# Value weights through SyncE's queue, early block copies on ScalarE, and a shorter arithmetic order for the last block

**Trace summary.** One profiled execution on the slowest core, in us unless ns is written; L12 is line 12 of the kernel. 1 busy time (PEld: TensorE's weight loads), 2 busy tenths in 40 slices (PEclk: granted clock), 3 DMA queues, 4 the chain that ended last, 5 costly groups with the idle time before them and its releaser, 6 DMA issues.

```text
span 781.3 us, 16077 instructions; the slowest of 8 cores (776.8 to 781.3 us)
## 1 busy us (share of the span) xinstructions
PE 751.3 (96%) x5724; PEld 395.4 (51%) x5724; DVE 370.2 (47%) x833; ACT 439.4 (56%) x807; POOL 130.0 (17%) x159
## 2 busy tenths in 40 slices
PE   4799999999999999999999999999999999999996
PEld 1354444455565555556655666556444444444442
DVE  2665555221745638457565654656532222222435
ACT  2345554477777777767877778677322222222443
POOL 1100000100100101002010100001232333222563
PEclk9999999999999999999999999999999999999998
DMA  8959893721000001001010101001592222100686
GB/s 175 251 166 239 198 204 77 124 36 29 15 2 2 15 16 29 2 2 29 3 27 1 29 2 29 1 2 29 121 189 42 41 42 37 31 15 1 200 310 245
DMA packets 42080, 58.71 MB, mean 75 GB/s; under 512 B 25969, under 2 KB 26353, under 8 KB 41746
## 3 DMA queue, kind: packets, MB, share of 16 engines
q1 hardware_dynamic: 33794, 40.11, 18.6%
q0 software_dynamic: 8064, 17.31, 14.0%
q10 hardware_dynamic: 144, 0.26, 0.1%
HBM read 60.81 MB, written 8.39 MB: 89 GB/s over the span
## 4 chain that ended last, share of the span: by engine, by line
PE 92%; DVE 2%; DMA 2%; issue 2%; ACT 1%; POOL 0%; DVEq 0%; ACTq 0%; POOLq 0%; SPq 0%
PE psum L1077 15%; PE psum L1036 15%; PE psum L1121 14%; PE psum L969 10%; PE psum L1016 10%; PE psum L960 7%; PE psum L1155 7%; PE psum L1138 7%; PE psum L1060 4%; DMA arena<-w_wide 2%; ACT arena L1212 1%; DVE arena L1361 1%; PE psum L1072 0%; PE psum L948 0%; DVE arena L1295 0%
## 5 line engine op out<-in xcount | busy, mean ns | idle before, releaser
L1197 ACT ACTIVATE arena<-psum 128x256 bf16<-128x256 f32 (+2 forms) x504 | 280.4, 647 | 83.4 <-PE psum L1016 58.6
L1036 PE MATMUL psum<-arena 128*128 128x130 bf16 x2176 | 150.4, 221 | 0.9 <-DVE arena L1420 0.8
L1036 PEld LDWEIGHTS psum<-arena 128*128 128x128 bf16 x2176 | 129.6, 98 | 32.2 <-issue 19.1
L1077 PE MATMUL psum<-arena 128*128 128x512 bf16 x512 | 135.1, 381 | 3.8 <-DVE arena L1361 2.5
L1121 PE MATMUL psum<-arena 128*128 128x512 bf16 x512 | 115.9, 379 | 0.0
L1233 ACT ACTIVATE arena<-psum,arena 128x512 f32<-128x512 f32 x64 | 44.0, 687 | 120.4 <-PE psum L1121 120.4
L1016 PE MATMUL psum<-arena 64*128 64x512 bf16 (+3 forms) x640 | 96.4, 351 | 1.2 <-ACT arena L1188 0.8
L1506 DVE SCALAR_TENSOR_TENSOR arena<-arena,psum 128x512 f32<-128x512 f32 x64 | 43.7, 687 | 112.0 <-PE psum L1138 112.0
L969 PE MATMUL psum<-arena 128*128 128x512 bf16 x384 | 91.2, 380 | 0.7 <-DVE arena L1361 0.7
L1121 PEld LDWEIGHTS psum<-arena 128*128 128x128 bf16 x512 | 50.0, 98 | 60.0
L960 PE MATMUL psum<-arena 128*128 128x512 bf16 x256 | 65.6, 402 | 7.9 <-DVE arena L1295 5.5
(11 more groups left out here) (93 smaller groups left out, 611.6 us busy)
## 6 DMA issues: line engine op xcount, KB each, us to landing
arena<-x_perm SPq DMA_DIRECT2D x48, 512.0 KB, 5.9
arena<-w_chunk POOLq DMA_DIRECT2D x42, 256.0 KB, 4.3
out_own<-arena SPq DMA_DIRECT2D x15, 512.0 KB, 3.9
arena<-w_y POOLq DMA_DIRECT2D x8, 256.0 KB, 5.8
arena<-wo_r POOLq DMA_DIRECT2D x1, 2048.0 KB, 21.0
arena<-w_wide POOLq DMA_DIRECT2D x4, 256.0 KB, 11.1
arena<-w_wide POOLq DMA_DIRECT2D x1, 1024.0 KB, 10.3
arena<-gpost SPq DMA_DIRECT2D x1, 512.0 KB, 6.6
```

Of the source, the lines that this page charges most:

```text
L1036: mm = engine.matmul(acc, lhsT=PT[n % NPT][:, 2 * kd + m, cb * 128:(cb + 1) * 128], rhs=V[:, kd * 16 + j, h, :], start=(opened.get(bk) != ...
L1077: mm = engine.matmul(bank(bk), lhsT=ring[w % NR][:, k, :], rhs=hTo[:, k, S_ORDER[t] * 512:(S_ORDER[t] + 1) * 512], start=(k == 0), stop=(k ...
L1197: ins = engine.activation(out=PT[n % NPT][:, a0:a1, c0 * 128:c1 * 128], in_=psum[:, a0:a1, c0 * 128:c1 * 128], func=AF.Exp, bias=bias, sca ...
```

**Timings so far.**

| What | Value |
|---|---|
| Median of 3 runs | 781.79 us (781.41 to 781.86) |
| The profiled execution: its time, and the span of its slowest core | 782.93 us, 781.3 us |
| TensorE matmul busy over the span | 751.3 us (96%) |
| VectorE, ScalarE, GpSimd busy | 370.2, 439.4, 130.0 us |
| TensorE busy in 0 to 40 us / 40 to 60 us / 60 to 80 us | 25.6 / 19.28 / 19.88 us |
| ScalarE's square of a 128x1024 x block, first one at 6.45 us | 1.06 us |
| VectorE's copy of a turned 128x1024 block | 0.69 us |

**Computes.**

```python
def hybrid_layer(x, ...):                         # x (4, 4096, 1024) fp32
    h = rms_norm(x, g_pre)
    proj = h @ w_in                               # 1024 -> 6144 columns
    q, k, v, z_a, cb, cc, cx, z_c, ga, gc = split(proj)
    o = diff_attention(q, k, v, lam, slopes)      # 4 heads, two causal softmax maps each, ALiBi
    o = rms_norm(o, subln_gain) * (1.0 - lam_init)
    y_attn = (o * silu(z_a)) @ w_attn_o
    u = causal_depthwise_conv(cc * cx, conv_w)    # width 3
    y_conv = ((cb * u) * silu(z_c)) @ w_conv_o
    y = sigmoid(ga + b_a) * y_attn + sigmoid(gc + b_c) * y_conv
    return x + rms_norm(y @ w_out, g_post)
```

**Change tried.** The value weights are loaded as fp32 into four buffers in the region of the keys, by SyncE's queue, behind the first x block and ahead of the others; ScalarE rounds each quarter to bf16 (after a first activation that only loads its function table). For blocks 1 to 9 ScalarE copies the turned block out of PSUM, and TensorE transposes block n+1 ahead of the value product of block n from block 1 on. VectorE normalizes three blocks ahead throughout. In the output stage GpSimd adds the residual of the last block but one too. For the last block, the sum of squares of the first half is put into a bias column, and the root takes the second half's sum with that bias.

```diff
@@ SyncE
-            x_load(1)
-            sp.wait_ge(d_wv[0], 16)
-            x_load(2)
-            sp.wait_ge(d_wv[2], 16)
-            x_load(3)
-            for n in range(4, 13):
+            for q in range(4):
+                engine.dma_start(out=wv_in[q], in_=w_wide[0][:, q * 1024:(q + 1) * 1024].rearrange("p (a b) -> p a b", a=2)).then_inc(d_wv[q], 16)
+            for n in range(1, 13):
+                if n >= NX:
+                    turn_block(n - NX)
                 x_load(n)
@@ TensorE
-                    pe.wait_ge(d_wv[kc // 2], 16)
+                    pe.wait_ge(s_wv, kc // 2 + 1)
...
             for n in range(NBLK):
-                if n < EARLY:
+                if n == 0:
                     values(n)
                     transposes(n + 1)
                 else:
@@ ScalarE
-            for n in range(3):
-                statistics(n)
+            act.wait_ge(s_eps, 1)
+            engine.activation(out=sd0[:, 39:40], in_=S_EPSD, func=AF.Square).then_inc(s_warm, 1)
+            statistics(0)
+            for q in range(4):
+                act.wait_ge(d_wv[q], 16)
+                engine.copy(out=wv[q], in_=wv_in[q]).then_inc(s_wv, 1)
+            statistics(1)
+            statistics(2)
             tile = 0
             for n in range(NBLK):
-                if n <= EARLY:
+                if by_act(n + 1):
+                    kd, i = BLOCKS[n + 1]
+                    act.wait_ge(s_turned, stored(n + 1))
+                    dst = hTo[:, :, i * 128:(i + 1) * 128] if kd == 0 else hTp[(i // 4) % 2][:, :, (i % 4) * 128:(i % 4 + 1) * 128]
+                    engine.copy(out=dst, in_=bank_bf16(stored(n + 1) % 2).rearrange("p (a b) -> p a b", a=KC)).then_inc(s_act_ht, 1)
+                if n <= DMA_FROM:
                     statistics(n + 3)
-                if n >= EARLY:
+                if n >= DMA_FROM:
                     statistics(n + 4)
...
-            act.wait_ge(s_tail, 3)
-            out_root(n)
+            act.wait_ge(s_tail, 1)
+            act.wait_ge(s_osq, n + 2)
+            engine.activation(out=sdf[:, n:n + 1], in_=ssf[:, n + 1:n + 2], func=AF.Sqrt, bias=S_HALF, scale=1.0 / D).then_inc(s_oroot, 1)
@@ VectorE
             norm(0)
             store_block(0)
             norm(1)
+            norm(2)
             for n in range(NBLK):
-                if n < EARLY:
+                if n == NBLK - 2:
+                    store_block(n + 1)
+                if BLOCKS[n][0] != 2:
                     store_values(n)
-                    store_block(n + 1)
-                    norm(n + 2)
-                else:
-                    store_block(n + 1)
-                    if n == EARLY:
-                        norm(n + 2)
-                    if BLOCKS[n][0] != 2:
-                        store_values(n)
-                    norm(n + 3)
+                norm(n + 3)
...
-                if n == NB - 2:
-                    ve.wait_ge(s_oscale, n + 1)
-                    ve.wait_ge(s_oadd, n)
-                    ve.wait_ge(d_xres[b], 16 * (n // NOS + 1))
-                    engine.tensor_tensor(out=ostage[b], in0=ostage[b], in1=xres[b], op=ALU.add).then_inc(s_oadd, 1)
...
                 ve.wait_ge(s_osq, n + half + 1)
+                if half == 0:
+                    engine.tensor_scalar(out=S_HALF, in0=ssf[:, n:n + 1], scalar1=1.0 / D, scalar2=4.0 * EPS, op0=ALU.mult,
+                                         op1=ALU.add).then_inc(s_tail, 1)
                 engine.tensor_tensor(out=ostage[b][:, cols], in0=bank(b0 + half), in1=gpost[:, cols], op=ALU.mult).then_inc(s_tail, 1)
-            engine.tensor_tensor(out=ssf[:, n:n + 1], in0=ssf[:, n:n + 1], in1=ssf[:, n + 1:n + 2], op=ALU.add).then_inc(s_tail, 1)
@@ GpSimd
-            for q in range(4):
-                engine.dma_start(out=wv[q], in_=w_wide[0][:, q * 1024:(q + 1) * 1024].rearrange("p (a b) -> p a b", a=2)).then_inc(d_wv[q], 16)
...
-            for n in range(NB - 2):
+            for n in range(NB - 1):
                 b = n % NOS
```

More of the change, by code:

```diff
@@ L28 @@
 NOS = 4
-EARLY = 10
 DMA_FROM = 10
@@ L683, in build_program @@
         grow = reg(kt_off, 4 * K, F32)
+        wv_in = [reg(kt_off + (4 + 4 * q) * K, 4 * K, F32).rearrange("p (a b) -> p a b", a=2) for q in range(4)]
         assert o <= ARENA_BYTES, o
@@ L717, in build_program @@
         S_NLAM = small[:, 8:9]
+        S_HALF = small[:, 9:10]
         S_NEGH = small[:, 12:16]
@@ L756, in build_program @@
         s_gpre = sem("gpre_copied")
+        s_warm = sem("function_table_loaded")
         s_square = sem("block_squared")
@@ L762, in build_program @@
         s_ht = sem("block_stored")
+        s_act_ht = sem("block_stored_by_scalar")
+        s_wv = sem("value_weights_rounded")
         s_vmm = sem("values_summed")
@@ L819, in by_dma, with by_act, wait_stored @@
             return DMA_FROM <= n < NBLK - 1
+        def by_act(n):
+            return 1 <= n < DMA_FROM
         def stored(n):
             return sum(1 for k in range(n + 1) if not by_dma(k))
+        def wait_stored(engine, n):
+            if by_act(n):
+                engine.wait_ge(s_act_ht, n)
+            else:
+                engine.wait_ge(s_ht, 1 if n == 0 else 2)
         def turned(n):
@@ L936, in block_ready @@
                 else:
-                    pe.wait_ge(s_ht, stored(n))
+                    wait_stored(pe, n)
             def transposes(n):
@@ L945, in transposes @@
                 if stored(n) > 2:
-                    pe.wait_ge(s_ht, stored(n) - 2)
+                    wait_stored(pe, [k for k in range(n) if not by_dma(k)][-2])
                 for kc in range(KC):
@@ L1281, in store_block @@
             def store_block(n):
-                if n >= NBLK or by_dma(n):
-                    return
                 kd, i = BLOCKS[n]
[L1285 to L1291, removed]
-                else:
-                    dst = hTh
+                dst = hTh if kd == 2 else hTo[:, :, i * 128:(i + 1) * 128]
                 ve.wait_ge(s_turned, stored(n))
@@ L1534, in vector_program @@
             ve.wait_ge(s_orecip, n + 1)
-            ve.wait_ge(s_tail, 2)
+            ve.wait_ge(s_tail, 3)
             ve.wait_ge(d_xres[b], 16 * (n // NOS + 1))
```

**Estimate beforehand.** The prediction took TensorE to bound the kernel to its end. Its gains, 3.5 (loop waits) + 0.5 (level) + 0.4 (DMA-turned block) + 0.7 (tail) = 5.1 us, took 781.8 to 776.7 us, range 774.5 to 779.7 us.

**After the run.** Change in run time: -0.47%.

The changed kernel takes 778.33 us (median of 5 runs, 777.94 to 778.83) against 781.86 us before (median of 5 runs, 781.41 to 782.77): ratio 0.9953, 95% interval 0.9939 to 0.9968. It is 3.5 us faster, inside the stated range, with 1.6 us less than the 5.1 us of the forecast's sum. The profiled execution took 777.94 us, that of the kernel before 782.93 us: this pair lies 5.0 us apart, 1.5 us more than the medians, so single cores of the two traces show more than the 3.5 us.

A forecast was written before the change was run, and what follows sets the result against it.

The forecast's parts named there:

- Time won ahead of the saturated stretch arrives at the end: TensorE, fifth block's value product at 34.4 us to last output product: 96% busy, so time won before it arrives undiminished.
- The loop's waits go, worth 3.5 us: Loop of product, transposes, VectorE store, product: five waits, 5.5 us; one kept, second block's lateness deducted, 3.5 us left.
- The second block barely moves, because its x lands at about the old time; half a microsecond: Second block's product, now behind the third block's transposes: x at about the old time, lateness costing about half a microsecond.
- TensorE leaves its slow level earlier, 0.5 us: TensorE without gaps may leave its slow level earlier (block's product 3.57 us there, 1.89 us later); 0.5 us counted.
- The wait for the first DMA-turned block may go, 0.4 us: The 0.8 us wait for the first DMA-turned block may go; half counted, 0.4 us.
- The end, 0.7 us: Tail: VectorE's addition and the halves' sum leave the chain, about 1.4 us; later store meets final halves; 0.7 us counted.
- The way to the other side: In-order ScalarE copies wait on later x, 1 us more per copy for nine blocks: 786 us; chance of slower 0.05.

**Why the time came out as it did.**

**The main cause: TensorE now transposes the next block ahead of the current block's value product.** Before, blocks 1 to 9 ran in a loop of transposes, copy out of PSUM and value product, in which TensorE had nothing to do during the copy: 5.5 us in five waits on the slowest core. Put ahead of the product, the transposes let the copy of block n+1 run under the product of block n. With TensorE's old order put back alone, the changed kernel took 784.19 us beside 782.74 us of the kernel before (ratio 1.0021, against 0.9953 with the new order): the order is worth 0.0068 of 782 us, about 5.3 us (by the two intervals an estimated 4.0 to 6.7 us), more than the whole measured gain of 3.5 us. This includes TensorE's clock level, which rose late again on the slowest core. VectorE's normalizing three blocks ahead stayed in that run, so it doesn't remove the waits by itself. The engine that copies is not the cause: with the copies back on VectorE and the new order kept, the kernel took 779.01 us, ratio 0.9955. Nor is it only ScalarE's longer copy that makes the old order slow: with VectorE copying and the weights on the new route in both kernels, the median core starts its first key tile at 36.75 us in the old order and at 32.62 us in the new one (the two also differ in how far ahead VectorE normalizes and in the end).

Point by point, as the forecast had it:

- *"Time won ahead of the saturated stretch arrives at the end": right.* From the first key tile to the last value product the cores of the kernel before take about 108.5 us (one of them 109.55 us), and from that product to the first output product 573.5 us; after the change it is 107.5 and 573.15 us. Nothing was given back later. The last third of a microsecond isn't explained by these runs.
- *"The loop's waits go, worth 3.5 us": right in the mechanism*, by the run with the old order. The forecast's own figures make 3.9 us: 5.5 us less one wait of 1.1 us and half a microsecond of lateness. From the second value product to the first key tile the fastest core before, all of it at the fast level, took 12.8 us; after the change the cores take 9.9 to 10.7 us, of which about 1.0 us is the second product's slow part. By these rows the waits gave about 3.6 us (an estimate), from which the next step's lateness has yet to be taken.
- *"The second block barely moves, because its x lands at about the old time; half a microsecond": this step failed.* The weights as fp32 in SyncE's queue stand ahead of x. The last quarter is rounded at 15.0 to 16.1 us on the slowest core, where the forecast had it landed by about 13 us, and ScalarE begins to square the second x block at 15.8 to 17.25 us on the eight cores, against 12.8 to 14.5 us before. The second block's product starts 2.6 us later on the slowest core (22.85 us against 20.27 us) and 2.8 us later on the median one (22.3 against 19.5 us). With the old route put back it starts at 20.8 us on the median core: about half of the lateness is the route, and the other half stays without it, as the product stands behind the third block's transposes, which wait 0.7 to 2.9 us there for that block's scaling. The route of the weights is a cost: put into the kernel before by itself, it made it 2.7 us slower (784.60 us, ratio 1.0034, interval 1.0024 to 1.0044). Inside the change the cost is smaller and not clear of the noise: with the old route put back, 777.57 us, ratio 0.9938 against 0.9953, overlapping intervals. The first key tile then starts at 31.09 us on the median core instead of 32.62 us.
- *"TensorE leaves its slow level earlier, 0.5 us": true of the slowest cores only, and mis-sized there.* Eight matmuls of 512 columns take 3.57 us at the slow level and 1.89 us at the fast one. Before, the matmuls turned fast between 17.4 and 29.1 us, depending on the core. From the second value product to the first key tile the fastest core took 12.8 us (19.11 to 31.92 us) and the slowest one 16.3 us (20.27 to 36.61 us), with the same instructions and waits of 0.9 to 1.2 us in both: 3.5 us of level alone. After the change every core runs at least part of the second product slow and turns fast with the third, earlier than the slowest core did before and later than the fastest; two cores that had been fast sooner fell back after the new wait for the second block. The first key tile then starts within 32.0 to 33.3 us on all cores, where before it was 31.9 to 36.6 us. As the slowest core is the metric, the slowest core's late rise was part of the time. Additional matmuls in TensorE's early idle time of the kernel before, and nothing else, brought 1.3 us (780.76 us, ratio 0.9983); they let six of eight cores start at 31.4 to 32.5 us, and two at 33.8 and 34.6 us. That shows the level as a part of the cause, and not its exact share in the change. The Trainium skill, "TensorE: Matmul & The Clock Gate", Part 1 (The HAM clock gate), says that the number of slow matmuls at the start differs from run to run of the same kernel, and that the ramp costs less than 1% of a typical span. Here the difference is seen between the cores of one execution, and the 3.5 us are 0.45% of the slowest core's 781.3 us.
- *"The wait for the first DMA-turned block may go, 0.4 us": it went wholly, and the stretch behind the first key tile is 1.0 us shorter.* It is just as short with the copies on VectorE or with TensorE's old order, and the wait is gone on all eight cores there and with the old route too. In the kernel before with the new route alone, the new end alone or the filled gaps, all eight cores still have it (0.7 to 1.8 us in total). What the three kernels without the wait share with the change, and the others lack, is that VectorE normalizes three blocks ahead from the start; that this is the reason was not run by itself.
- *"The end, 0.7 us": mis-sized, it is about 0.2 us.* The arithmetic behind the last product did get shorter: on the slowest cores the last store is issued 3.65 us after TensorE's end (769.17 to 772.82 us) instead of 4.99 us (773.94 to 778.93 us). But GpSimd's addition takes 2.35 us where VectorE's took 1.22 us. The store of the block before the last goes out right ahead of the last halves, and these land 3.3 us after their issue instead of 2.1 us. 1.3 us less work and 1.2 us more transfer leave 0.2 us from TensorE's end to the end of the span on the median core (7.23 us against 7.47 us; 6.95 to 7.35 us in all kernels with the new end, 7.38 to 7.47 us in those with the old one), and the new end put alone into the kernel before gave no difference in its time (ratio 0.9997).
- *The way to the other side, a loss of 4 us because ScalarE copies each block behind a statistic that waits for a later x, didn't come about*: moving the copies back to VectorE didn't speed up the kernel (779.01 us, ratio 0.9955 against 0.9953).
- *Not in the forecast:* ScalarE's new first activation lets its first square start at 5.26 instead of 6.45 us, but the first block's transposes start at 11.10 us on both slowest cores, so nothing came of it there.

In one sum for the median core: 1.1 us up to the first key tile, 1.0 us to the last value product, 0.35 us behind it and 0.2 us at the end make its 2.7 us; the slowest core gained more ahead of the first key tile, 3.3 us in the profiled pair (36.61 to 33.28 us). The forecast had counted 4.0 us up to the first key tile. That the time still fell into the range is in part luck: the second block's lateness took over 2 us more than counted and the end gave 0.5 us less, while the stretch behind the first key tile gave 0.6 us more and the slowest core had a late rise to lose.

**What to carry to other kernels.**

Where an in-order engine feeds itself through a copy on another engine, put the next block's first step ahead of this block's last one: here the order is what took the copy off the path, while the faster copier only shortened the waits (about 1.1 us with VectorE's copy, 1.3 us with ScalarE's). Weights moved ahead in a queue move everything behind them back, so look at what the next wait ends on before you count the gain. When several engines finish together, work taken from the path can come back as longer transfers; read the time from issue to landing of the final stores as well as the arithmetic.

**What was not expected of the hardware.**

Cores that run the same program in the same execution came to TensorE's fast level between 17.4 and 29.1 us, and in the kernel before this made most of the 4.5 us between the spans of the fastest and the slowest (3.5 us by their rows). A rise can also be lost again: in the changed kernel two cores that had turned fast idled for 2.8 and 3.0 us, waiting for the second block, and ran at a granted clock of 0.50 from about 20 until 23.0 and 23.9 us. Filling TensorE's idle time before the loop with 26 short matmuls didn't settle it: one core stayed at the slow level until about 23.5 us all the same, and another one that was fast at 13.2 us ran a product in 3.42 us, most of it slow, at 19.5 us after three waits of 0.85 to 1.64 us. Two 256 KB stores that landed 2.0 and 2.1 us after their issue on the slowest core took 3.3 us each once a 512 KB store went out just ahead of them; over all cores and kernels it is 2.0 to 2.7 us with the old end and 2.8 to 3.6 us with the new one.
